# Issuing 177 device-memory copies from SyncE's queue instead of ScalarE's

## What was changed

The branch that issues a copy is taken out of ScalarE's program and put into SyncE's, at the same places of `order`. The copies, their sizes, their semaphore and the wait for all of them at the end of SyncE's program stay as they are.

```diff
--- before.py
+++ after.py
@@ -1387,8 +1387,6 @@
                 if u.h == 1:
                     q.wait_ge(s_ldl, u.ln + 1)
                     act.activation(out=ld[:, :], in_=ld[:, :], func=AF.Exp, scale=-1.0).then_inc(s_ldx, 1)
-            elif what == "bulk":
-                act.dma_start(out=RCOPY[u][1], in_=RCOPY[u][0]).then_inc(d_bulk, 16)
             elif what == "piece":
                 if u == "squares":
                     q.wait_ge(s_score, last_a + 1)
@@ -1880,6 +1878,8 @@
                         q.wait_ge(s_pj, NPJ)
                     sp.dma_start(out=XR[xi][:, :], in_=x_d[r0:r0 + 128, 512 * half:512 * half + 512]).then_inc(d_xr[xi], 16)
                     n_xr += 1
+            elif what == "bulk":
+                sp.dma_start(out=RCOPY[u][1], in_=RCOPY[u][0]).then_inc(d_bulk, 16)
             elif what == "piece" and u in ("rows0", "rows1", "rows2"):
                 g = int(u[-1])
                 q.wait_ge(s_sdve, 20 + 2 * g)
```

## The program it belongs to

```python
h = rms_norm(x, gain);  parts = split(h @ w_in)            # q, k, v of all heads, two silu gates, two merge gates
# mixer A: three groups, window/dilation (128,1), (512,4), (2048,16), merged by their softmax denominators
# mixer B: sliding window of 128, 8 query heads on 2 kv heads, a sink per head
y = x + (sig(g_A) * (A * silu(z_A)) @ P_A + sig(g_B) * (B * silu(z_B)) @ P_B) @ W_out
# samples: the same with keys and values from the caches; each cache is also an output, moved on by one row:
new_kv = stack([concat([cache_k, k_new])[:, -keep:], concat([cache_v, v_new])[:, -keep:]])   # keep = 128, 512, 2048, 128
```

## The kernel as it stood

| what | value |
|---|---|
| median of 3 runs | 2282.02 us (2273.93 to 2332.05) |
| profiled execution, its own time | 2275.69 us |
| profiled execution, span of the slowest core | 2274.1 us |
| spans of the 8 cores | 2248.9 to 2274.1 us |
| TensorE matmul busy | 1896.1 us (83%) |
| VectorE busy | 1248.9 us (55%) |
| ScalarE busy | 1221.5 us (54%) |
| GpSimd busy | 424.6 us (19%) |
| DMA, mean | 170 GB/s |

### One profiled run, no edit

One profiled execution on the slowest core, in us unless ns is written; L12 is line 12 of the kernel. 1 busy time (PEld: TensorE's weight loads), 2 busy tenths in 40 slices (PEclk: granted clock), 3 DMA queues, 4 the chain that ended last, 5 costly groups with the idle time before them and its releaser, 6 DMA issues.

```text
span 2274.1 us, 44235 instructions; the slowest of 8 cores (2248.9 to 2274.1 us)
## 1 busy us (share of the span) xinstructions
PE 1896.1 (83%) x14352; PEld 1075.4 (47%) x14352; DVE 1248.9 (55%) x1948; ACT 1221.5 (54%) x2190; POOL 424.6 (19%) x513
## 2 busy tenths in 40 slices
PE   3677776988889888899788887775877999999996
PEld 1454544555546555565355554342433445444442
DVE  3544455455455454545445545674674667766763
ACT  3544565676666666667466666784887211111110
POOL 0132101212122121121211211331222111111111
PEclk8798888999999889999799988998997999999998
DMA  7498644589646794479954696899464588777665
GB/s 174 136 224 219 158 139 135 159 185 194 178 149 163 163 206 142 149 165 188 179 142 156 157 185 136 156 172 173 119 164 117 174 207 232 196 211 200 179 192 146
DMA packets 133134, 387.66 MB, mean 170 GB/s; under 512 B 15392, under 2 KB 87600, under 8 KB 128656
## 3 DMA queue, kind: packets, MB, share of 16 engines
q10 hardware_dynamic: 5680, 178.06, 32.3%
q1 hardware_dynamic: 97024, 119.95, 19.0%
q0 software_dynamic: 30208, 86.82, 18.3%
HBM read 360.08 MB, written 230.06 MB: 260 GB/s over the span
## 4 chain that ended last, share of the span: by engine, by line
PE 55%; ACT 17%; issue 11%; DVE 7%; DMA 7%; ACTq 2%; another core or an unknown queue 0%; POOL 0%; DVEq 0%; SPq 0%; POOLq 0%
PE ps L1106 16%; PE ps L1103 9%; PE ps L1217 8%; PE ps L1164 5%; PE ps L1144 5%; PE ps L1236 4%; ACT nl L1346 3%; PE ps L1249 3%; PE ps L1117 3%; DMA sa<-ra 3%; ACT expt L1363 2%; ACT sq L1322 2%; DVE pt L1535 2%; ACT nl L1338 2%; ACT nl L1336 1%
## 5 line engine op out<-in xcount | busy, mean ns | idle before, releaser
L1106 PE MATMUL ps<-xT,rw 128*128 128x512 bf16 x2368 | 632.2, 402 | 20.5 <-DMA xT<-scr_x 9.8
L1535 DVE TENSOR_TENSOR pt<-expt,mask 128x512 bf16<-128x512 f32 x512 | 386.3, 771 | 245.8 <-ACT expt L1363 229.7
L1106 PEld LDWEIGHTS ps<-xT,rw 128*128 128x128 bf16 x2368 | 236.9, 105 | 257.2 <-issue 69.6
L1363 ACT ACTIVATE expt<-ps 128x512 f32<-128x512 f32 x512 | 295.3, 596 | 78.9 <-PE ps L1144 69.6
L1346 ACT ACTIVATE nl<-ps,epsS 128x512 f32<-128x512 f32 x257 | 175.2, 682 | 165.1 <-PE ps L1117 163.8
L1322 ACT ACTIVATE sq<-ps 128x512 bf16<-128x512 f32 x257 | 149.3, 581 | 194.1 <-PE ps L1106 193.5
L1103 PE MATMUL ps<-rw,xT 128*128 128x128 bf16 x3328 | 238.8, 234 | 10.2 <-issue 10.0
L1103 PEld LDWEIGHTS ps<-rw,xT 128*128 128x128 bf16 x3328 | 227.1, 124 | 19.3 <-issue 13.7
L1117 PE MATMUL ps<-sq,bonesB 128*128 128x512 bf16 x257 | 102.5, 399 | 150.3 <-ACT sq L1322 131.1
L1164 PE MATMUL ps<-pt,rd 128*128 128x128 bf16 (+1 forms) x1280 | 189.2, 279 | 30.4 <-DVE tt L1548 20.9
L1752 POOL COPY ra<-sq 128x512 bf16<-128x512 bf16 x64 | 57.9, 905 | 655.1 <-DVE sq L1495 654.0
(11 more groups left out here) (173 smaller groups left out, 2521.1 us busy)
## 6 DMA issues: line engine op xcount, KB each, us to landing
xT<-scr_x SPq DMA_DIRECT2D x40, 1024.0 KB, 9.3
sa<-ca ACTq DMA_DIRECT2D x32, 1020.0 KB, 8.9
ra<-ca POOLq DMA_DIRECT2D x48, 512.0 KB, 7.3
rw<-win POOLq DMA_DIRECT2D x72, 256.0 KB, 12.0
rb<-x SPq DMA_DIRECT2D x32, 512.0 KB, 5.6
rb<-xh SPq DMA_DIRECT2D x16, 512.0 KB, 8.3
scr_x<-xT POOLq DMA_DIRECT2D x8, 1024.0 KB, 8.5
scr_ab<-ra SPq DMA_DIRECT2D x64, 128.0 KB, 5.5
```

Of the source, the lines that this page charges most:

```text
L1106: ins = pe.matmul(bank[:, 0:u.ncols], lhsT=wt[:, n, :], rhs=rhs, start=(n == 0), stop=(n == 7))
L1363: act.activation(out=EXPT[u.t % 3][:, :], in_=PS[3 + u.st][:, :], func=AF.Exp, scale=0.125).then_inc(s_exp, 1)
L1535: dve.tensor_tensor(out=PT[u.t % 4][:, :].rearrange("p (a c) -> p a c", c=256), in0=EXPT[u.t % 3][:, :].rearrange("p (a c) -> p a c", c=25 ...
```

## Expected

Bound by the TensorE-ScalarE round up to about 1,737 us, then by TensorE alone; 2282 - 27 (freed issues) + 3 (shared queue) + 4 (late last copy) = 2262 us, predicted as 2260 us, range 2230 to 2295.

## On the chip

New time over old: 1.0108, so slower.

With the change the kernel takes 2304.71 us (median of 8 runs), against 2278.8 us for the kernel before in the same session: a ratio of 1.0108, 95% interval 1.0077 to 1.0139. It is slower by about 25 us; the prediction was 2260 us, range 2230 to 2295. The profiled execution took 2304.3 us, its slowest core 2302.7 us. (The median is taken over all runs; the ratio leaves out the runs in which the cores of one die ran at a lower clock.)

A forecast was written before the change was run, and what follows sets the result against it.

The forecast's parts named there:

- The step that failed: SyncE's queue: window loads can come behind copies; little expected on the path, 3 us for row stores and last output tiles.
- The counter-case: SyncE's in-order queue holds loads behind copies at eight block changes and in mixer B, 5 to 10 us each; ends at 2310 us.
- The expected gain of 27 us: ScalarE's stream: 176 issues of 517 ns and one longer leave; of at most 45 us on the chain, a good half gained.
- The final stage: Last stage, TensorE's alone for 500 of 537 us, with some 24 of the copies: gains nothing.
- The end: Last copy, 2032 KB in 16.9 us, may start after the sample output: up to 17 us longer, about even, 4 us mean.

## Looking back

### Why the prediction was wrong

The prediction said faster by about 20 us and the kernel became slower by about 25 us.

**The main cause.** The copies lost their pace. On ScalarE each copy waited, without any wait of its own, for the work ahead of it in that engine's stream; on SyncE, which at the end of the halo stage has nothing to wait for, six copies of 1 MB went out within 4.33 us at 188 us. The weight load that GpSimd issues at 195 us (256 KB) then landed 44 to 50 us after its issue instead of 11 to 14, and TensorE waited 37.9 us for weights where it had waited 6.6. While it waited, GpSimd's queue got as many packets through as SyncE's (148 and 150 from 205 to 235 us on one core, and within 6 of each other on every core), but each large packet of a copy took 64 KB and 6.1 us, one of the weight load 2 KB. Holding back these six copies and, as SyncE issues in order, the loads of x behind them, with all 177 copies still on SyncE's queue, brought the kernel to 2272.58 us, 0.4% below the kernel before; moving only these six to SyncE cost 1.06% by itself; and with three started early instead of six the wait was 19.4 us and the time 2288.57 us. The three together show this stall to be the cause. The delay of a weight load does not need SyncE's queue: in the kernel before, on four of the eight cores a weight load issued at 230 to 233 us took 26 to 29 us, with ScalarE's copies of 236 to 244 us beside it; there TensorE waited for such a load 1.9 us at most. Six copies started together on ScalarE's queue were not tried.

**The step that failed** is the one that looked for harm only inside SyncE's own queue: "its transfers now share one queue with the copies: a window load of 9.3 us can come behind a copy of 8.9 us", with 3 us set aside for it. The delay inside SyncE's queue was there: the first three of its next loads of x (512 KB each), issued behind the six copies, took 50 to 55 us to land on every core, before 10 to 14 us. But no engine is seen to wait for them. The harm was to another queue, GpSimd's, through the DMA engines that all queues share, and the sum had no term for it: the first group of 40 matmuls behind the halo stage came 34 us later (273 us for 240), against 3 us set aside for all harm by shared transfers. A second sentence, "On SyncE's side an issue costs nothing, since this queue mostly waits", missed what it implies: an engine that mostly waits in some places runs far ahead in others, and what has no wait of its own starts there at once. The timeline of the kernel before had it: SyncE has issued its last halo load by 190 us and its next instruction is a load of x at 194 us, while ScalarE's first copy was at 217.9 us (core 4). The Trainium skill, "DMA: Bandwidth & Descriptors", section "Issuing engines are not separate DMA queues", says that DMAs of all issuing engines end up on the same 16 DMA engines and interleave. The traces agree: the DMA engines' share was above 1.0 from 200 to 230 us while GpSimd's load did not land.

**The counter-case** of the prediction ended at 2310 us, near the measured 2305, but by the wrong mechanism, so its number is luck: it had loads held behind copies at each block change and in mixer B, all along the run. Window loads landed in 9.4 us as before (9.3), and between the halo stage and the final stage the kernel became shorter, not longer.

**The expected gain of 27 us** from 177 freed issues came in part. From that first group of 40 matmuls to the first gate matmul, that is over both mixers, the kernel before took 1480 us (median of cores). The kernel after took 1463 us; four others with all copies on SyncE and nothing added took 1465, 1465, 1473 and 1477. So the gain is 4 to 17 us, one profile each. When ScalarE was made to issue 177 tiny transfers of 496 ns at the copies' places, it took 1481 us. That fits issues as the source of the gain, but is only 4 us away from the nearest kernel without them, so it is not shown. Something else changed there too, the stores of the samples' new rows: the chain of waits held 60 us (median of cores) of them before and 32 after. Why, and what it brought, was not tested.

**The final stage** was to gain nothing; it lost 6 us between first and last gate matmul (483.6 to 489.7 us). That goes with the queue of the copies: all five further kernels with the copies on SyncE took 490 to 492 us, and the one with only six of them there 484.3 us. The chain shows part of it at the first load of sample caches by GpSimd, here of core 0 before, then after:

```profile
1739.44 5.10 DMA ra<-ca
```

```profile
1756.06 12.31 DMA ra<-ca
```

The median of the cores is 5.3 us before and 9.3 after. That this is the stall's mechanism in small was not tried by a run of its own.

**The end.** The last copy did come behind the samples' work, issued at 2293.7 us of 2302.7, as feared. Its 2032 KB landed in 8.7 us, not 16.9, and with it moved ahead of that work (and the first six copies held back) the stretch behind the last gate matmul fell from 53.3 to 47.5 us. Against the kernel before that stretch grew by only 1 us, and the last loads of x were quicker. These are the chain's pieces of core 5 before, and of core 4 after:

```profile
2222.87 7.31 DMA y<-ld
2230.24 12.47 DMA ld<-x
...
2248.64 3.55 DMA y<-nl
2252.25 3.42 DMA nl<-x
```

```profile
2260.77 3.55 DMA y<-nl
2264.38 3.15 DMA nl<-x
2268.94 3.85 DMA y<-nl
2272.85 4.01 DMA nl<-x
```

On ScalarE the last two copies (1 and 2 MB) went out 0.6 us apart at 2224 us, into these loads; on SyncE they go out some 40 us apart, between its waits. So here the move improved the pace, which was not tested by itself.

### What to carry to other kernels

A DMA without a wait is paced by whatever stands ahead of it in its engine's stream; moving it to an idle queue changes when it starts, not only who pays for the issue. Before such a move, find the stretches in which the new engine has no waits, count the bytes it will issue there, and look at which small, urgent loads of *any* queue fall into them; then give the bulk transfer an explicit wait on the work it used to follow. Mind that such a wait also holds back whatever the engine issues behind it. Here one such wait on six of 177 copies was the difference between 1.1% slower and 0.4% faster.

### What the runs showed of the hardware

- A 256 KB load by GpSimd, with 3 MB and 6 MB of copies issued by SyncE 4 to 7 us ahead of it, took 25 to 29 and 44 to 50 us to land, against 11 to 14 us without, though its queue is another one. On two of eight cores it took only 19 and 26 us beside 6 MB; there the copies' first packets started latest. In the stall both queues moved the same number of packets (150 and 148 in 30 us, with 4.68 and 0.36 MB). The Trainium skill, "DMA: Bandwidth & Descriptors", section "Queues, rings and completion order", says that a DMA engine takes turns between its queues packet by packet. The equal counts agree with that, and by such turns each small packet waits for a large one.
- Cutting a contiguous copy into 8 to 12 KB rows in the access pattern left the number of recorded packets of SyncE's queue at 102,704, and the copies' packets at 64 KB.
- An issue of a copy takes the issuing engine 517 ns on ScalarE; on SyncE 589 ns in the median and up to 7,954 ns.
- From 200 to 240 us, nearly all of it TensorE's wait, the granted clock was 0.50 of full speed, the level of 1.2 GHz, and 0.83 in the 10 us after it (core 4). In the kernel before, where the wait was 7 us long, it was 0.50 from 200 to 210 us and 0.86 in the next 10 us.
